# Query and key projections of the second block in Strassen's seven-product form

## The chip, the cores and the metric

The kernel runs as one program on one core of a Trainium2 chip. The metric is the device time of one execution in microseconds (us), lower is better. A core has TensorE (PE, matmuls into PSUM), VectorE (DVE), ScalarE (ACT), GpSimd (POOL) and SyncE (SP, which here only issues loads), each with its own stream of instructions. They wait for each other by semaphores. All data are float32.

## The reference, cut to what matters

The whole program is two blocks: a first one (feed-forward layers, a hybrid attention mixer, an RWKV mixer) on 272 tokens, and a second one of two layers (differential attention, a gated recurrence, a large expert lookup) on 256 tokens. The change touches one matrix product of each layer of the second block, the columns of `w_in` that make `q` and `k`:

```python
def token_mixer(x, w_in, lambda_qk, subln_g, conv_w, ...):
    B, S, _ = x.shape                    # 1, 256, 1024
    m = x @ w_in                         # w_in is 1024 x 7168
    cuts = [ATTN_W, 2 * ATTN_W, 3 * ATTN_W, ...]     # ATTN_W = 1024
    q, k, v, xr, gr, gates = jnp.split(m, cuts, axis=-1)
    q = q.reshape(B, S, ATTN_HEADS, 2, HEAD_DIM)
    k = k.reshape(B, S, ATTN_HEADS, 2, HEAD_DIM)
    ...
    ya = diff_attention(q, k, v, lambda_qk, subln_g, lam_init)
```

In layer 0 the input is the first block's output after its final RMS norm.

## The kernel before

Everything is kept transposed: features on the 128 partitions, tokens along the free dimension. `h` is [128, 8, 256], and `q` and `k` are the first 16 of 48 output tiles `z[:, m, :]` (128 features x 256 tokens). The program is a list of phases (`phase`, L163), each with its own semaphores and a barrier at its end; within a phase every engine runs a stream of its own in the order in which the code is written.

**The phase of the change** (from L2153) makes `q` and `k`, then `v`, and some small constants. The weights of `q` and `k` come in 8 tiles of 1 MB, called tiles 0 to 7 here. One tile holds two output tiles (`h` in the layout), each of 8 blocks of 128 x 128. Two slots (region 0 of `weight_ring`) hold tiles in turn. Tiles 0 and 1 were loaded in the phase before. SyncE runs `w.rest` (L198): before it loads tile n it waits until tile n-2 is done on TensorE. Behind tile 7 it issues, without a wait, the first two tiles of the next phase into region 1. ScalarE issues the weights of `v` (`wv`, four loads of 1 MB) after tiles 0, 2, 4 and 6.

TensorE runs `gemm_pe` (L268): per output tile 8 matmuls, weights stationary, 256 tokens moving, into one of four PSUM banks. VectorE moves each bank to `z` (L2211 in layer 0, with the multiplication by the norm's reciprocal root `rs2`; L2213, a copy, in layer 1). In layer 0 TensorE works on `scaled`, the input without the norm's factor, and VectorE makes the normalised `h` (L2206) ahead of its evictions. Then TensorE makes `v` (L2193) with 32 matmuls of 512 columns in banks 4 to 7.

**A stage that is like the changed one.** `ffn` (L330) of the first block runs in seven-product form already. There, too, a weight tile is cut in four quarters by halves of the inner dimension (`e`) and output tile (`h`), and the tokens in two halves `lo` and `hi`. VectorE makes four sums of weight quarters per tile (L561, L567, L572, L578) and, once, four sums of the input. Seven products of 4 matmuls each go to four banks, three of them onto an earlier one (L407). VectorE adds partials (`second` L652, `third` L656). The last product of a tile goes onto bank 3 and so waits for `third`. That stage has three slots for tiles: SyncE loads tile n when tile n-3 is done (L387). Its fourth run, on 256 tokens, has the shapes of the changed stage.

The lines that set the order of loads in the phase:

```python
# Weights.rest, L203: tile_ready is counted `per` times in a tile
eng.wait_ge(tile_ready, (2 * i + s - 1) * per)
eng.dma_start(self.slot(region, s, wide), tile(2 * i + s)).then_inc(self.landed[region][s], 16)
# ffn, L386: the stage with three slots
for n_ in range(3, KF):
    sp.wait_ge(S.products, PRODUCTS * (n_ - 2))
    load(n_)
```

Of the kernel before, what the change touches and what calls it, by code (L numbers as in the profile page):

```python
# [2063 lines left out]
T2 = SEQ  # L2064
# [35 lines left out]
def second_block(nc, a, w, h, scaled, spare, cst, psum, psum_all):  # L2100

    with ExitStack() as ctx:
# [36 lines left out]
        for l in range(DEPTH):  # L2139
            tile = {n: (lambda i, n=n: a[n][l, i]) for n in ("w_in2", "br_attn", "br_lru", "w_out2", "peer_q")}  # L2140
            with ExitStack() as mixer:
# [12 lines left out]
                with ExitStack():  # L2154
                    wv = area(free, KD, D)
                    with phase(nc, "tile_ready", "bank_free", "vectors", "v_weights", "v_ready", "soft_exp", "soft_log", "lam_sums", "lam_exp",
                               "constants", "root", "h_ready", shared=w.landed[0]) as (block, S):
# [27 lines left out]
                        def _(pe):  # L2185
                            gemm_pe(pe, w, 0, NQK // 2, 2, h if l else scaled, banks[0:4], S.tile_ready, S.bank_free)
# [11 lines left out]
                        def _(dve):  # L2198
                            step = Steps(dve, S.dve_step)
                            step(dve.memset(z[:, :, 0:PADC], 0.0))  # L2200
                            dve.sem_inc(S.bank_free, 4)
                            if l == 0:
                                dve.wait_ge(S.root, 1)
                                step(dve.reciprocal(rs2[:, :], rs2[:, :]))
                                for m in range(KD):
                                    dve.tensor_tensor(h[:, m, :], scaled[:, m, :], rs2[:, :], ALU.mult).then_inc(S.h_ready, 1)  # L2206
                            with dve.Fori(0, NQK // 4) as i:
                                for b in range(4):
                                    dve.wait_ge(S.tile_ready, 4 * i + b + 1)
                                    if l == 0:  # L2210
                                        dve.tensor_tensor(z[:, 4 * i + b, PADC:], banks[b], rs2[:, :], ALU.mult).then_inc(S.bank_free, 1)  # L2211
                                    else:
                                        dve.tensor_copy(z[:, 4 * i + b, PADC:], banks[b]).then_inc(S.bank_free, 1)  # L2213
# [1074 lines left out]
```

## Time and profile before

| | us |
|---|---|
| median of 3 runs | 3508.43 (3508.38 to 3513.5) |
| the profiled execution | 3508.08 |
| its span on the core | 3506.3 |
| TensorE busy | 3179.8 (91%) |
| VectorE busy | 2199.1 (63%) |
| ScalarE busy | 710.7 (20%) |
| weight tile load, 1 MB, issue to landing | 4.8 to 5.1, 6.9 in the phase of the change |

Times in the trace count from the start of the span. The phase of the change stands in it twice: from 1515.9 us (layer 0) and from 2507.8 us (layer 1). One float32 matmul leaves two records in the trace, so 16 matmuls are 32 records. The granted clock is given in shares of 2.4 GHz; 0.50 is 1.2 GHz.

### The profile page before, as it was taken

What the parts mean: (1) busy time and instruction counts of PE and PEld (TensorE: products, weight loads), DVE (VectorE), ACT (ScalarE), POOL (GpSimd) and SP (SyncE); (2) the same over time, 40 slices, a digit from 0 to 9 for tenths busy, and PEclk for the clock granted to TensorE, in tenths of its full rate; (3) what the DMA queues carried; (4) which work ended last, traced back from release to release, by engine and by line L of the source; (5) the groups of instructions that cost most, each with busy time, mean ns of one, the idle gap of its engine ahead of it and who ended that gap; (6) DMA issues with size and microseconds to landing.
All of it is one profiled execution on the core that took longest, in us unless ns stands there. A gap on an engine that the chain in (4) does not pass through costs nothing. (4 is left out here: it accounts for less than half of the span.)

```text
span 3506.3 us, 54158 instructions
## 1 busy us (share of the span) xinstructions
PE 3179.8 (91%) x20154; PEld 2378.5 (68%) x20154; DVE 2199.1 (63%) x5583; ACT 710.7 (20%) x1749; POOL 595.9 (17%) x516
## 2 busy tenths in 40 slices
PE   8999889999989999999998978887899988888887
PEld 8997479999968979987885433343578864344433
DVE  7843648778676548732447777776414468677775
ACT  1110321111131211101322222222212322222222
POOL 0000000000000000000004544444100035444442
PEclk9999599999999999999998999999999999999988
DMA  5443014454412014452349999999634479999997
GB/s 188 161 167 121 1 61 157 161 180 173 141 58 88 4 73 169 161 203 84 120 192 389 421 421 422 422 421 422 274 128 157 168 289 421 421 422 422 422 422 329
DMA packets 116002, 829.00 MB, mean 236 GB/s; under 512 B 12784, under 2 KB 14320, under 8 KB 17424
## 3 DMA queue, kind: packets, MB, share of 16 engines
q0 software_dynamic: 73728, 536.90, 36.8%
q1 hardware_dynamic: 39488, 273.59, 21.4%
q10 hardware_dynamic: 2576, 15.59, 1.3%
q8 instruction: 146, 2.39, 0.3%
q14 instruction: 64, 0.52, 0.0%
HBM read 824.99 MB, written 1.05 MB: 236 GB/s over the span
## 5 line engine op out<-in xcount | busy, mean ns | idle before, releaser
L3013 PE MATMUL psum_all<-expert_rows,const_sb 128*128 128x512 f32 x2048 | 963.7, 628 | 186.1 <-ACT const_sb L2925 185.0
L2612 POOL DMA_INDIRECT expert_rows<-in_peer_uv_dram,head_experts x512 | 595.7, 1164 | 2865.6 <-issue 1944.4
L3013 PEld LDWEIGHTS psum_all<-expert_rows,const_sb 128*128 128x128 f32 x2048 | 401.4, 200 | 730.7 <-issue 468.7
L2764 DVE CUSTOM_DVE_ANT_0 expert_rows<-expert_rows,xn 128x1024 f32<-128x1024 f32 x512 | 616.7, 1223 | 263.2 <-DMA expert_rows<-in_peer_uv_dram,head_experts 259.2
L2268 PE MATMUL psum_all<-x,weight_ring 128*128 128x256 f32 x1024 | 228.6, 381 | 0.0
L2925 ACT ACTIVATE const_sb<-cst,head_weights 128x128 f32<-128x128 f32 x496 | 158.6, 390 | 324.4 <-DVE head_weights L2775 299.9
L2268 PEld LDWEIGHTS psum_all<-x,weight_ring 128*128 128x128 f32 x1024 | 191.7, 190 | 28.8 <-issue 3.5
L407 PE MATMUL psum_all<-xn,weight_ring 128*128 128x136 f32 (+1 forms) x1408 | 193.5, 281 | 15.4 <-PEq L174 9.5
L407 PEld LDWEIGHTS psum_all<-xn,weight_ring 128*128 128x128 f32 x1408 | 177.9, 193 | 16.2 <-DMA weight_ring<-in_ffn_in_dram 9.5
L280 PE MATMUL psum_all<-xn,weight_ring 128*128 128x272 f32 (+1 forms) x640 | 147.7, 394 | 2.5 <-DVE expert_rows L2211 1.4
L407 PE MATMUL psum_all<-xn,weight_sums 128*128 128x136 f32 (+1 forms) x1056 | 143.5, 279 | 0.6 <-DVEq L631 0.6
L280 PEld LDWEIGHTS psum_all<-xn,weight_ring 128*128 128x128 f32 x640 | 123.4, 193 | 26.4 <-DVE expert_rows L2211 2.2
L2921 ACT ACTIVATE dots<-dots 128x4 f32<-128x4 f32 x124 | 25.4, 205 | 560.5 <-DVE dots L2764 560.5
L407 PE MATMUL psum_all<-input_sums,weight_sums 128*128 128x136 f32 (+1 forms) x1056 | 133.2, 279 | 0.1
L407 PEld LDWEIGHTS psum_all<-xn,weight_sums 128*128 128x128 f32 x1056 | 131.8, 192 | 1.0 <-issue 1.0
L407 PEld LDWEIGHTS psum_all<-input_sums,weight_sums 128*128 128x128 f32 x1056 | 127.2, 192 | 0.4 <-issue 0.4
L516 ACT ACTIVATE gate<-gate 128x272 f32<-128x272 f32 (+1 forms) x88 | 37.5, 427 | 359.4 <-DVE gate L601 359.4
L561 DVE TENSOR_TENSOR weight_sums<-weight_ring 128x512 f32<-128x512 f32 (+1 forms) x102 | 68.4, 671 | 59.1 <-PE psum_all L407 55.7
L407 PE MATMUL psum_all<-hidden,weight_ring 128*128 128x136 f32 (+1 forms) x704 | 88.6, 278 | 0.0
L2995 PE MATMUL psum_all<-x,weight_ring 128*128 128x256 f32 x384 | 84.8, 379 | 0.0
L407 PEld LDWEIGHTS psum_all<-hidden,weight_ring 128*128 128x128 f32 x704 | 84.5, 190 | 0.0
L2995 PEld LDWEIGHTS psum_all<-x,weight_ring 128*128 128x128 f32 x384 | 73.0, 190 | 15.0 <-issue 5.7
(579 smaller groups left out, 4806.8 us busy)
## 6 DMA issues: line engine op xcount, KB each, us to landing
weight_ring<-in_ffn_in_dram SPq DMA_DIRECT2D x88, 1024.0 KB, 4.9
weight_ring<-in_w_in_dram SPq DMA_DIRECT2D x48, 1024.0 KB, 4.8
weight_ring<-in_ffn_out_dram SPq DMA_DIRECT2D x32, 1024.0 KB, 5.1
weight_ring<-in_ffn_out_dram SPq DMA_DIRECT2D x16, 768.0 KB, 4.3
weight_ring<-in_hyb_in_dram SPq DMA_DIRECT2D x12, 1024.0 KB, 4.9
weight_ring<-in_peer_q_dram SPq DMA_DIRECT2D x12, 1024.0 KB
expert_rows<-in_w_v_dram ACTq DMA_DIRECT2D x8, 1024.0 KB
weight_ring<-in_br_attn_dram SPq DMA_DIRECT2D x8, 1024.0 KB, 7.2
```

The costliest lines, as they stand in the source:

```text
L280: mm = pe.matmul(banks[s * halves + h], wt[:, h, k, :], rhs[:, k, :], start=(k == 0), stop=(k == ktiles - 1))
L407: mm = pe.matmul(out, left(j), right(j), start=first and j == js[0], stop=end and j == js[-1], skip_group_check=onto)
L516: act.activation(gate[:, p % 2, :], gate[:, p % 2, :], ACT.Silu).then_inc(S.gate_ready, 1)
L561: dve.tensor_tensor(ws[:, 0], wt[:, 1, :, 0, :], wt[:, 1, :, 1, :], ALU.add).then_inc(S.weight_sums, 1)
L2268: mm = pe.matmul(late_bank(t)[:, half * T2:(half + 1) * T2], wt[:, half, k, :], h[:, k, :], start=(k == 0), stop=(k == KD - 1))
L2612: pool.indirect_dma_start(out=rows[:, j, :], out_offset=None, in_=a["peer_uv"], in_offset=bass.IndirectOffsetOnAxis(ap=idx[:, n, j:j + 1], ...
L2764: dve.tensor_tensor_reduce(row, row, xt[:, n, :], 1.0, 0.0, ALU.mult, ALU.add, dots[:, n, j:j + 1]).then_inc(S.dotted, 1)
L2921: act.activation(dots[:, n, at], dots[:, n, at], ACT.Gelu_apprx_tanh).then_inc(S.gelus, 1)
L2925: act.activation(diag[:, j, :], ident, ACT.Copy, scale=wts[:, n, j:j + 1]).then_inc(S.diagonals, 1)
L2995: mm = pe.matmul(query_bank[:, c, :], wt[:, c, k, :], h[:, k, :], start=(k == 0), stop=(k == KD - 1))
L3013: mm = pe.matmul(sums(n, half), diag[:, j, :], rows[:, j, D + half * 512:D + (half + 1) * 512], start=False, stop=last and j == TOPK - 1)
```

## The change

TensorE no longer runs `gemm_pe` for the query and key tiles. For each weight tile p it now runs seven products of four matmuls, 128 tokens wide, 28 matmuls where 16 of 256 stood. VectorE makes the four weight sums of tile p+1 while tile p is on TensorE, four input sums once, and the partials. ScalarE copies two banks per tile to SBUF, and issues the `wv` loads behind its copies of tiles 0, 2, 4 and 6. The banks are used in two sets of four (`quad`). The factor `rs2` of layer 0 is applied to two finished output tiles at once (`scale_pair`), and `h` is made two tiles at a time in steps 2 to 5. `w.rest` is called with the new counter (7 per tile), its wait stays two tiles back. TensorE waits for all evictions before `v`. Loops on TensorE and VectorE are written out.

```diff
-                            w.rest(sp, 0, tile["w_in2"], W2, NQK // 2, S.tile_ready, 2)
+                            w.rest(sp, 0, tile["w_in2"], W2, QK, S.products, PRODUCTS)
...
-                            for k in range(0, KD, 2):
-                                act.wait_ge(S.tile_ready, 2 * k + 2)
-                                act.dma_start(wv[:, k:k + 2, :], a["w_v2"][l][:, k:k + 2, :]).then_inc(S.v_weights, 16)
+                            for p in range(QK):
+                                act.wait_ge(S.products, PRODUCTS * p + 1)
+                                if p >= 2:
+                                    act.wait_ge(S.second, p - 1)
+                                act.activation(part[:, P1, p % 2, :], quad(p)[0], ACT.Copy).then_inc(S.copied, 1)
+                                act.wait_ge(S.products, PRODUCTS * p + 2)
+                                if p >= 2:
+                                    act.wait_ge(S.fourth, p - 1)
+                                act.activation(part[:, P5, p % 2, :], quad(p)[1], ACT.Copy).then_inc(S.copied, 1)
+                                if p % 2 == 0:
+                                    act.dma_start(wv[:, p:p + 2, :], a["w_v2"][l][:, p:p + 2, :]).then_inc(S.v_weights, 16)
...
-                            gemm_pe(pe, w, 0, NQK // 2, 2, h if l else scaled, banks[0:4], S.tile_ready, S.bank_free)
+                            for p in range(QK):
+                                bank, wt, ws = quad(p), raw(p), wsum[:, p % 2]
+                                pe.wait_ge(w.landed[0][p % 2], 16 * (p // 2 + 1))
+                                if p >= 2:
+                                    pe.wait_ge(S.taken, 3 * (p - 1))
+                                product(bank[0], lambda j: wt[:, 0, j, 0, :], lambda j: x_in[:, j, 0, lo])
+                                pe.wait_ge(S.weight_sums, 4 * p + 1)
...
+                                product(bank[1], lambda j: ws[:, 0, j, :], lambda j: tin[:, 0, j, :])
...
+                                product(bank[2], lambda j: ws[:, 1, j, :], lambda j: tin[:, 1, j, :])
...
+                                product(bank[3], lambda j: ws[:, 2, j, :], lambda j: tin[:, 2, j, :])
+                                pe.wait_ge(S.copied, 2 * p + 1)
+                                product(bank[0], lambda j: wt[:, 0, j, 1, :], lambda j: x_in[:, j, 1, lo], onto=True)
+                                pe.wait_ge(S.copied, 2 * p + 2)
+                                pe.wait_ge(S.weight_sums, 4 * p + 4)
+                                product(bank[1], lambda j: ws[:, 3, j, :], lambda j: x_in[:, j, 1, hi], onto=True)
+                                pe.wait_ge(S.third, p + 1)
...
+                                product(bank[3], lambda j: wt[:, 1, j, 1, :], lambda j: tin[:, 3, j, :], onto=True)
+                            pe.wait_ge(S.taken, 3 * QK)
...
+                            def weight_sum(p, n):
+                                wt, ws = raw(p), wsum[:, p % 2]
+                                if n == 0:
+                                    dve.wait_ge(w.landed[0][p % 2], 16 * (p // 2 + 1))
...
+                            for n in range(4):
+                                weight_sum(0, n)
+                                input_sum(n)
+                            second_part(0)
+                            third_part(0)
                             step(dve.memset(z[:, :, 0:PADC], 0.0))
...
-                            with dve.Fori(0, NQK // 4) as i:
...
+                            for p in range(QK):
+                                if p + 1 < QK:
+                                    weight_sum(p + 1, 0)
+                                    weight_sum(p + 1, 1)
+                                if p:
+                                    second_part(p)
+                                if p + 1 < QK:
+                                    weight_sum(p + 1, 2)
+                                if p:
+                                    third_part(p)
+                                if p + 1 < QK:
+                                    weight_sum(p + 1, 3)
+                                take(p)
+                                if l == 0:
+                                    scale_pair(p)
```

On VectorE, the loop of layer 0 before (one pass evicts four output tiles, that is two weight tiles; `expert_rows` is the arena in which `z` lies, and `rs` is `rs2`):

```order
L2207 ISA
L2211 ISA
L2211 TENSOR_TENSOR expert_rows<-psum_all,rs 128x256
L2209 REGISTER_ALU
L2211 ISA
L2211 TENSOR_TENSOR expert_rows<-psum_all,rs 128x256
L2209 REGISTER_ALU
```

And after, one step of layer 0 (here p = 1) in the numbering of the changed kernel: L2266 the weight sums of tile p+1, L2280 `second`, L2286 `third`, L2292 to L2299 the evictions, L2306 the scaling:

```order
L2266 TENSOR_TENSOR expert_rows<-weight_ring 128x512
L2266 TENSOR_TENSOR expert_rows<-expert_rows,weight_ring 128x512
L2280 TENSOR_TENSOR expert_rows<-expert_rows,psum_all 128x128
L2266 TENSOR_TENSOR expert_rows<-weight_ring 128x512
L2286 TENSOR_TENSOR expert_rows<-expert_rows,psum_all 128x128
L2266 TENSOR_TENSOR expert_rows<-weight_ring,expert_rows 128x512
L2292 COPY expert_rows<-psum_all 128x128
L2294 TENSOR_TENSOR expert_rows<-expert_rows,psum_all 128x128
L2297 TENSOR_TENSOR expert_rows<-expert_rows 128x128
L2299 TENSOR_TENSOR expert_rows<-expert_rows,psum_all 128x128
L2306 TENSOR_TENSOR expert_rows<-expert_rows,rs 128x2x256
```

Where two evictions per weight tile stood, there are ten instructions and a scaling, and the first sum of the next weight tile stands ahead of both partials of this one.

On TensorE, the same place before (one pass of the loop, two weight tiles):

```order
L276 ISA
L280 MATMUL psum_all<-xn,weight_ring 128x256 x8
L276 REGISTER_ALU
L280 MATMUL psum_all<-xn,weight_ring 128x256 x8
L276 ISA
L280 MATMUL psum_all<-xn,weight_ring 128x256 x8
L276 REGISTER_ALU
L280 MATMUL psum_all<-xn,weight_ring 128x256 x8
```

And after, one weight tile (products on raw weights name `weight_ring`, those on sums only `expert_rows`, where the sums lie):

```order
L2209 MATMUL psum_all<-xn,weight_ring 128x128 x4
L2209 MATMUL psum_all<-expert_rows 128x128 x12
L2209 MATMUL psum_all<-xn,weight_ring 128x128 x4
L2209 MATMUL psum_all<-xn,expert_rows 128x128 x4
L2209 MATMUL psum_all<-expert_rows,weight_ring 128x128 x4
```

The first line, the three products on sums, and two products onto banks 0 and 1 come first. The last line is the product onto bank 3, which stands behind the wait for `third`.

## Rows read from the trace of the kernel before

**Rows 1.** Slices: both stages, and feed-forward; busy us by engine, clock, DMA.
```profile
core 0: us, PE busy (x) PEld busy (x) DVE busy (x) ACT busy (x) POOL busy (x), PEclk, DMA share, GB/s
1337.00:1357.00 20.00, 20.00 (x181) 20.00 (x180) 17.09 (x46) 3.25 (x11) 0.00 (x0) 1.00 0.48 171
1515.60:1575.20 59.60, 57.46 (x256) 49.43 (x257) 10.99 (x25) 6.08 (x8) 0.00 (x0) 0.97 0.61 226
2507.80:2568.70 60.90, 58.82 (x258) 50.29 (x259) 6.54 (x16) 4.47 (x6) 0.00 (x0) 0.96 0.61 227
```

**Rows 2.** Waits, 1510 to 1620 us: total us, times, longest.
```profile
DVE expert_rows L2211 <- PE psum_all L280: 47.6, 15, 4.0
...
PE psum_all L280 <- DVE expert_rows L2211: 1.4, 2, 0.7
```

**Rows 3.** Timeline of both stages: start us, duration, engine, line, operation [idle before <-releaser].
```profile
1515.93 15.18 PEld L280 LDWEIGHTS psum_all<-xn,weight_ring 128*128 128x128 f32 x64 [1.09 <-DVEq L2201]
...
1528.22 0.42 DVE L2211 TENSOR_TENSOR expert_rows<-psum_all,rs 128x256 f32 x1 [3.02 <-PE psum_all L280]
1531.67 0.42 DVE L2211 TENSOR_TENSOR expert_rows<-psum_all,rs 128x256 f32 x1 [3.03 <-PE psum_all L280]
...
1532.23 4.83 PEld L280 LDWEIGHTS psum_all<-xn,weight_ring 128*128 128x128 f32 x23 [1.12 <-DVE expert_rows L2211]
...
1575.17 0.41 PEld L2193 LDWEIGHTS psum_all<-expert_rows,x 128*128 128x128 f32 x2
...
2507.78 10.28 PEld L280 LDWEIGHTS psum_all<-x,weight_ring 128*128 128x128 f32 x38 [2.67 <-DVEq L2201]
...
2568.00 0.41 PEld L2193 LDWEIGHTS psum_all<-expert_rows,x 128*128 128x128 f32 x2
```

**Rows 4.** Timeline of the feed-forward stage at the border of two tiles.
```profile
1353.44 0.97 PEld L407 LDWEIGHTS psum_all<-input_sums,weight_ring 128*128 128x128 f32 x8
...
1354.33 0.97 PEld L407 LDWEIGHTS psum_all<-xn,weight_ring 128*128 128x128 f32 x8
...
1354.64 0.33 SPq L382 DMA_DIRECT2D weight_ring<-in_ffn_in_dram  x1
```

**Rows 5.** Loads (us to landing last), then slices of one load issued at 1531.70.
```profile
weight_ring<-in_ffn_in_dram SPq DMA_DIRECT2D x88, 1024.0 KB, 4.9
...
weight_ring<-in_w_in_dram SPq DMA_DIRECT2D x8, 1024.0 KB, 6.9
...
1532.00:1533.00 1.00, 0.76 (x4) 0.69 (x5) 0.10 (x1) 0.00 (x0) 0.00 (x0) 1.00 0.40 66
...
1535.00:1536.00 1.00, 1.00 (x6) 0.88 (x5) 0.00 (x0) 0.00 (x0) 0.00 (x0) 1.00 0.78 328
```

**Rows 6.** Timeline of the feed-forward stage's first tile, fourth run.
```profile
1302.04 1.08 PEld L407 LDWEIGHTS psum_all<-xn,weight_ring 128*128 128x128 f32 x8
...
1307.08 0.69 DVE L561 TENSOR_TENSOR weight_sums<-weight_ring 128x512 f32<-128x512 f32 x1
...
1309.21 0.28 DVE L656 TENSOR_TENSOR partial<-partial,psum_all 128x128 f32<-128x128 f32 x1
...
1309.54 0.97 PEld L407 LDWEIGHTS psum_all<-input_sums,weight_ring 128*128 128x128 f32 x8 [1.13 <-DVE partial L656]
...
1310.43 0.75 PEld L407 LDWEIGHTS psum_all<-xn,weight_ring 128*128 128x128 f32 x6
```

**Rows 7.** TensorE's idle stretches (timeline), and slices with the granted clock.
```profile
1264.02 1.34 PE L261 MATMUL psum_all<-rw_inverse,early_cst 16*128 16x256 f32 x5 [2.31 <-DVE rw_inverse L2039]
...
1266.00:1267.00 1.00, 1.00 (x6) 0.74 (x5) 0.97 (x3) 0.00 (x0) 0.00 (x0) 0.71 0.00 0
...
1273.00:1274.00 1.00, 1.00 (x6) 0.83 (x5) 0.00 (x0) 0.00 (x0) 0.00 (x0) 0.88 0.00 0
...
1301.32 0.67 PE L231 MATMUL psum_all<-norm_sums,cst 128*128 128x256 f32 x2 [2.43 <-PEq L171]
...
1304.00:1305.00 1.00, 0.95 (x9) 0.79 (x9) 0.85 (x3) 0.74 (x2) 0.00 (x0) 1.00 1.02 434
...
1851.16 1.19 PE L3045 MATMUL psum_all<-x,expert_rows 128*128 128x128 f32 x4 [4.06 <-ACT x L2882]
...
1850.00:1851.00 1.00, 0.00 (x0) 0.00 (x0) 0.96 (x4) 0.38 (x2) 0.75 (x1) 0.55 0.93 352
```

More of the change, by code:

```diff
@@ L2155, in second_block @@
                     wv = area(free, KD, D)
-                    with phase(nc, "tile_ready", "bank_free", "vectors", "v_weights", "v_ready", "soft_exp", "soft_log", "lam_sums", "lam_exp",
+                    QK, KP, HALF, PRODUCTS = NQK // 2, KD // 2, T2 // 2, 7
+                    lo, hi = slice(0, HALF), slice(HALF, T2)
+                    beside = free + KD * D
+                    wsum = arena[:, beside:beside + 2 * 4 * KP * P].rearrange("p (b s j m) -> p b s j m", b=2, s=4, j=KP)
+                    beside += 2 * 4 * KP * P
+                    tin = arena[:, beside:beside + 4 * KP * HALF].rearrange("p (s j t) -> p s j t", s=4, j=KP)
+                    beside += 4 * KP * HALF
+                    part = arena[:, beside:beside + 4 * 2 * HALF].rearrange("p (q b t) -> p q b t", q=4, b=2)
+                    P1, P5, U2, U3 = range(4)
+                    x_in = (h if l else scaled).rearrange("p (j e) t -> p j e t", e=2)
+                    raw = lambda p: w.slot(0, p % 2, W2).rearrange("p (h j e m) -> p h j e m", h=2, j=KP, e=2)
+                    quad = lambda p: [psum[4 * (p % 2) + i][:, 0:HALF] for i in range(4)]
+                    with phase(nc, "products", "weight_sums", "input_sums", "copied", "second", "third", "fourth", "taken", "scaled_out", "vectors", "v_weights", "v_ready", "soft_exp", "soft_log", "lam_sums", "lam_exp",
                                "constants", "root", "h_ready", shared=w.landed[0]) as (block, S):
@@ L2185, in _, with product @@
                         def _(pe):
[L2186 removed]
+                            def product(out, left, right, onto=False):
+                                for j in range(KP):
+                                    mm = pe.matmul(out, left(j), right(j), start=j == 0 and not onto, stop=j == KP - 1, skip_group_check=onto)
+                                mm.then_inc(S.products, 1)
+                            for p in range(QK):
[5 more added lines that the diff above has]
+                                pe.wait_ge(S.weight_sums, 4 * p + 1)
+                                if p == 0:
+                                    pe.wait_ge(S.input_sums, 1)
+                                product(bank[1], lambda j: ws[:, 0, j, :], lambda j: tin[:, 0, j, :])
+                                pe.wait_ge(S.weight_sums, 4 * p + 2)
+                                if p == 0:
+                                    pe.wait_ge(S.input_sums, 2)
+                                product(bank[2], lambda j: ws[:, 1, j, :], lambda j: tin[:, 1, j, :])
+                                pe.wait_ge(S.weight_sums, 4 * p + 3)
+                                if p == 0:
+                                    pe.wait_ge(S.input_sums, 3)
+                                if p == 1 and l == 0:
+                                    pe.wait_ge(S.root, 1)
+                                product(bank[3], lambda j: ws[:, 2, j, :], lambda j: tin[:, 2, j, :])
[5 more added lines that the diff above has]
+                                pe.wait_ge(S.third, p + 1)
+                                if p == 0:
+                                    pe.wait_ge(S.input_sums, 4)
+                                product(bank[3], lambda j: wt[:, 1, j, 1, :], lambda j: tin[:, 3, j, :], onto=True)
@@ new lines, in second_part, with third_part @@
+                            def second_part(p):
+                                dve.wait_ge(S.products, PRODUCTS * p + 3)
+                                dve.wait_ge(S.copied, 2 * p + 1)
+                                dve.tensor_tensor(part[:, U2, p % 2, :], part[:, P1, p % 2, :], quad(p)[2], ALU.add).then_inc(S.second, 1)
+                            def third_part(p):
+                                dve.wait_ge(S.products, PRODUCTS * p + 4)
+                                dve.wait_ge(S.second, p + 1)
+                                dve.tensor_tensor(part[:, U3, p % 2, :], part[:, U2, p % 2, :], quad(p)[3], ALU.add).then_inc(S.third, 1)
```

43 lines of the change are left out of this document (34 added, 9 removed).

## Prediction

> **What bounds the kernel now.** I first read the slices of the two stages that the change rewrites, the query and key projections of layer 0 and layer 1 of the second block [rows 1]. TensorE is busy for 57.46 of 59.6 us and 58.82 of 60.9 us, while VectorE works for 10.99 and 6.54 us: TensorE sets these stages. The list of waits agrees, since VectorE's evictions wait 47.6 us for TensorE and TensorE waits for them only 1.4 us in all [rows 2]. What comes before and behind is a serial chain with barriers around each phase, so whatever TensorE gains or loses here until it starts the value projection (L2193) moves the end of the kernel by as much. I therefore price the stage from TensorE's first weight load to the first of L2193: 1515.93 to 1575.17, 59.24 us, and 2507.78 to 2568.00, 60.22 us [rows 3]. A weight tile (two output tiles, 16 matmuls 256 wide) takes two halves of 3.45 us (from 1528.22 to 1531.67), 6.90 us. The remaining 4 to 5 us per stage are a first tile at the half clock (mean granted clock 0.97 and 0.96 [rows 1]) and a stop of about 1 us before tiles 2, 4 and 6, of which the restart at 1532.23 is one [rows 3].
>
> **The change, part by part.**
>
> *The arithmetic.* Each weight tile becomes 7 products of 4 matmuls 128 wide. The feed-forward stage of the first block already runs this form with the same shapes, and there one product lasts 0.89 us (1353.44 to 1354.33 [rows 4]). Seven make 6.25 us where 6.90 stood: 0.65 us less per tile, 16 tiles, a gain of 10.4 us if TensorE were still the bound. The feed-forward stage shows that this can be had: 20.00 us busy in 20.00 us [rows 1].
>
> *The loads.* This is where the two stages part. The feed-forward stage loads tile n when tile n-3 is done, into a third slot. The helper `rest` that stays here loads tile p+1 when tile p-1 is done, that is, at the start of tile p. SyncE issues 0.31 us after the product that releases it has given way to the next (1354.33 to 1354.64 [rows 4]), and a 1 MB tile lands 4.9 us after its issue [rows 5]. Before, nothing but TensorE waited for it, and only at the end of a 6.9 us tile. Now VectorE needs it for the first weight sum of tile p+1.
>
> *VectorE's order.* In each step stands: sums 0 and 1 of tile p+1, partial `second` of tile p, sum 2 of p+1, partial `third` of p, sum 3, evictions of p. TensorE's last product of tile p waits for `third`. So the wait for the weights of p+1 stands in front of work that tile p itself needs. VectorE is free early: after the last eviction it has the scaling of two output tiles and two multiplications, each no longer than the 0.69 us of the 512-element sum [rows 6], so about 2 us, hidden in the 5.2 us until the landing. From the landing on, the feed-forward stage shows the same chain without a stop: first sum at 1307.08, `third` at 1309.21, the released weight load at 1309.54 [rows 6]. That is 2.13 + 0.33 = 2.46 us, then 0.89 us for the product. A tile thus lasts 0.31 + 4.9 + 2.46 + 0.89 = 8.56 us, and TensorE, done with six products after 5.36 us, stands idle for 2.3 us of them.
>
> *Other traffic.* ScalarE issues the value weights (1 MB each) in tiles 0, 2, 4 and 6, after its second copy, some 2 us behind SyncE's load of the next tile. For tiles 2, 4 and 6 the two overlap. The bounds are 4.9 us (alone) and 6.9 us, the median of the before stage, where both start together [rows 5]. Alone, most bytes come after the first microsecond (66 GB/s at 1532, 328 GB/s at 1535 [rows 5]), so roughly half the tile still has to share. I take the middle, 5.85 us: 9.5 us per tile. Tile 0 collides with nothing, since tile 1 is there already.
>
> *First and last tile.* The feed-forward stage runs its tile 0, with input sums between the weight sums, from 1302.04 to 1310.43, 8.39 us [rows 6]. Here VectorE reaches the two partials 1.5 us earlier, but TensorE begins at half clock, as before. I keep 8.4 us for both layers; 7.0 and 9.5 are the bounds. The reciprocal of the norm now follows the partials and delays the first sum of tile 1, but tile 1 ends by the landing of tile 2 in any case. Tile 7 has no next tile, 6.25 us. The value projection now waits for all evictions, the last of them behind the last product: VectorE's eviction, about 0.3 us, and twice a signal; I take 0.7 us.
>
> *Sum without the clock.* 8.4 + 3 x 8.56 + 3 x 9.5 + 6.25 + 0.7 = 69.5 us per layer. Against 59.24 and 60.22 that is +10.3 and +9.3 us, together +19.6 us. The ScalarE copies (about 0.3 us each) run beside products 2 to 4. The normalised `h`, now made in steps 2 to 5, is there long before L2193. Both cost nothing. The order of loads on SyncE and of the memset is unchanged in effect.
>
> *The clock.* Each layer gets six idle stretches of 2.3 to 3.3 us on TensorE, once per tile. Such stretches have gone both ways: after 2.31 us of idling before 1264.02 the granted clock fell to 0.50 (1.2 GHz) at 1266.4 and came back at 1273.2; after 2.43 us before 1301.32 it stayed 1.00 (2.4 GHz); in the 4.06 us before 1851.16 it fell [rows 7]. One fall costs at least the product that follows at half pace, 0.9 us, and up to about 1.5 us once the slack of the next tile is used. Bounds: no fall, and 12 falls x 1.5 = 18 us. I take every second stretch, 6 x 1.0 = 6 us.
>
> So the stages cost +25.6 us: 3508.1 us, the profiled execution's own time (the median of the runs is 3508.4, no difference here), becomes **3534 us**.
>
> Of the landing, the trace gives 4.9 us for 1 MB [rows 5]. The Trainium skill (DMA: Bandwidth & Descriptors, Anatomy of one DMA — SWDGE (gpsimd) path) fits a transfer as 2.0 us plus its bytes at 436 GB/s, which is 4.4 us for this tile. By that the sum would come out about 6 us lower (12 tiles x 0.5 us); the fit is for another path of issue, so I keep the row.
>
> **The rivals.**
>
> *Rival A, faster: the wait for the next tile does not hold the partials back.* This would be so if VectorE got past a waiting sum, or if the weights were early. Then TensorE is the bound: 8.4 + 7 x 6.25 + 0.7 = 52.9 us per layer, against 59.24 and 60.22: -13.7 us, 3494 us. For it speaks the feed-forward stage, with the same VectorE order and no stop [rows 1]; against it, that stage's third slot, and that every VectorE row of the trace starts in program order [rows 6]. The deciding point is a landing within 2.6 us of a tile's start (6.25 - 0.89 - 2.46 = 2.9, less 0.31 for the issue), and the rows say 4.9.
> The Trainium skill (TensorE: Matmul & The Clock Gate, Architectural detail: the array is 16× 32×32, not 1× 128×128) calls VectorE's queue a strict first-in-first-out; by that rule Rival A falls and the forecast's wait stands, and the trace's order agrees [rows 6].
>
> *Rival B, no change: the stall is only partly there.* Tiles of 7.2 us in the mean would give 8.4 + 6 x 7.2 + 6.95 = 58.6 us, level with before. It needs landings near 3.3 us, when the data alone come over more than 3 us. Little speaks for it.
>
> *Rival C, much slower: the gaps keep the clock down for good.* With 7 products of 1.79 us a tile lasts 12.5 us, a layer 8 x 12.5 + 0.7 = 100.7 us, together +82 us, 3590 us. Against it: at half pace TensorE no longer idles, and in each case of the trace steady work brought the clock back within 7 us [rows 7].
>
> **How the numbers follow.** Forecast (the landing of the next tile sets the tile, some clock falls) 0.86, Rival A 0.07, Rival B 0.04, Rival C 0.03. About 0.2%, 7 us, is what a measurement of this kernel can tell from no change. Rival A is faster by more than that, B within it, the forecast and C slower: 0.07, 0.04, 0.89. The low end: no fall (-6), even tiles at 5.2 us landing (-4), first tiles 1.2 us shorter (-2.4): about 3521; I take 3519. The high end: 12 falls at 1.5 (+12), even landings at 6.9 (+6): 3552. The range 3519 to 3552 leaves out the rivals and the tails of the forecast, about 2 in 10.
>
> **What would show it.** In the profile after, TensorE should be busy about 50 us of some 71 in each of the stages, with one gap per tile in front of the last product, released by VectorE's third partial. VectorE's first weight sum should show idle time released by the weight DMA, some 3 us each in six steps per layer. Successive SyncE loads should stand 8.5 to 10 us apart, where they stand 7 to 7.8 now. Odd tiles should be about 1 us shorter than even ones. The clock should show single falls. Proof against me would be tile steps near 6.3 us (Rival A), or an idle VectorE with TensorE solid at 0.50 (Rival C). If the gaps are there but the landing is not the releaser, the step on the loads is wrong.

## The result, and the profile after

The changed kernel takes 3525.1 us (median of 5 runs, 3523.0 to 3529.1) where the kernel before takes 3508.4: a ratio of 1.005, 95% interval 1.0039 to 1.006. It is 16.6 us slower; the forecast had 25.6. The profiled execution is one of the slower of its runs, 3528.1 us with a span of 3526.3 against 3508.1 with 3506.3, so 20.0 us have to be found in the trace.

In the changed kernel L2209 is the product, L2266 the weight sum, L2280 and L2286 are the partials `second` and `third`, L2292 to L2299 the evictions, L2248 the value projection. The ends of both stages on the timeline (start us, duration, engine, line, operation, idle before and its releaser):

```profile
1518.11 0.47 PEld L2209 LDWEIGHTS psum_all<-xn,weight_ring 128*128 128x128 f32 x2 [0.69 <-issue]
...
1584.65 0.30 PEld L2248 LDWEIGHTS psum_all<-expert_rows,x 128*128 128x128 f32 x2 [0.57 <-DVE expert_rows L2299]
...
2516.37 0.50 PEld L2209 LDWEIGHTS psum_all<-x,weight_ring 128*128 128x128 f32 x2 [2.29 <-issue]
...
2588.73 0.30 PEld L2248 LDWEIGHTS psum_all<-expert_rows,x 128*128 128x128 f32 x2 [0.57 <-DVE expert_rows L2299]
```

That is 66.5 and 72.4 us where [rows 3] has 59.24 and 60.22: +7.3 and +12.1, together 19.4 of the 20.0 us. The rest of the program did not take part. The slices over the same stretches, beside [rows 1] (PE, PEld, DVE, ACT and POOL busy, granted clock, DMA share, GB/s):

```profile
1518.10:1584.60 66.50, 58.37 (x448) 57.06 (x448) 43.10 (x101) 10.48 (x24) 0.00 (x0) 0.90 0.56 201
2516.40:2588.70 72.30, 60.35 (x448) 59.02 (x448) 33.93 (x86) 8.81 (x22) 0.00 (x0) 0.87 0.52 185
```

TensorE now idles for 8.1 and 12.0 us, and its granted clock in the mean is 0.90 and 0.87 (0.97 and 0.96 before). The list of waits tells who is waited for (total us, times, longest), first in layer 0, then in layer 1:

```profile
DVE expert_rows L2266 <- DMA weight_ring<-in_w_in_dram: 18.3, 6, 4.0
...
PE psum_all L2209 <- DVE expert_rows L2286: 7.8, 6, 2.2
...
DVE expert_rows L2266 <- DMA weight_ring<-in_w_in_dram: 29.4, 6, 6.5
...
PE psum_all L2209 <- DVE expert_rows L2286: 11.6, 6, 3.9
```

Where [rows 2] had VectorE waiting for TensorE, VectorE's first weight sum now waits for the weights in six tiles per layer, and TensorE waits six times for `third`. In layer 1 one wait of each kind stands out, 6.5 and 3.9 us. Tile 1 of layer 0 on the timeline:

```profile
1525.98 0.97 PEld L2209 LDWEIGHTS psum_all<-xn,weight_ring 128*128 128x128 f32 x8
...
1526.43 9.03 SPq L204 DMA_DIRECT2D weight_ring<-in_w_in_dram  x2
...
1531.31 0.69 DVE L2266 TENSOR_TENSOR expert_rows<-weight_ring 128x512 f32<-128x512 f32 x1 [1.28 <-DMA weight_ring<-in_w_in_dram]
1532.04 0.69 DVE L2266 TENSOR_TENSOR expert_rows<-expert_rows,weight_ring 128x512 f32<-128x512 f32 x1
1532.65 0.28 DVE L2280 TENSOR_TENSOR expert_rows<-expert_rows,psum_all 128x128 f32<-128x128 f32 x1
1532.85 0.68 DVE L2266 TENSOR_TENSOR expert_rows<-weight_ring 128x512 f32<-128x512 f32 x1
1533.45 0.28 DVE L2286 TENSOR_TENSOR expert_rows<-expert_rows,psum_all 128x128 f32<-128x128 f32 x1
...
1533.78 0.97 PEld L2209 LDWEIGHTS psum_all<-expert_rows,weight_ring 128*128 128x128 f32 x8 [2.36 <-DVE expert_rows L2286]
...
1534.67 1.30 PEld L2209 LDWEIGHTS psum_all<-xn,weight_ring 128*128 128x128 f32 x8
```

This is a closed chain: tile start to SyncE's issue 0.45 us, issue to first sum 4.88, first sum to released weight load 2.47, late product 0.89, which ends the tile (1534.67) and releases the next load. Together 8.69 us. From the start of tile 1 to that of tile 7 the mean tile is 8.63 us in layer 0 (1525.98 to 1577.74) and 9.25 us in layer 1 (2525.14 to 2580.64). What lengthens layer 1 stands in its tile 2 (timeline, then slices, in which the last three numbers are clock, DMA share and GB/s):

```profile
2534.20 0.34 SPq L204 DMA_DIRECT2D weight_ring<-in_w_in_dram  x1
2535.84 0.33 ACTq L2191 DMA_DIRECT2D expert_rows<-in_w_v_dram  x1
2540.79 0.69 DVE L2266 TENSOR_TENSOR expert_rows<-weight_ring 128x512 f32<-128x512 f32 x1 [6.45 <-DMA weight_ring<-in_w_in_dram]
...
2543.26 2.07 PE L2209 MATMUL psum_all<-expert_rows,weight_ring 128*128 128x128 f32 x8 [3.89 <-DVE expert_rows L2286]
...
2545.51 0.33 SPq L204 DMA_DIRECT2D weight_ring<-in_w_in_dram  x1
```

```profile
2541.00:2542.00 1.00, 0.00 (x0) 0.00 (x0) 0.97 (x2) 0.00 (x0) 0.00 (x0) 1.00 0.51 213
2542.00:2543.00 1.00, 0.00 (x0) 0.00 (x0) 1.00 (x4) 0.00 (x0) 0.00 (x0) 0.58 0.04 16
2543.00:2544.00 1.00, 0.74 (x3) 0.74 (x4) 1.00 (x5) 0.00 (x0) 0.00 (x0) 0.50 0.00 0
```

The load needed 6.59 us from its issue to the first sum (a value load had started 1.6 us behind it), TensorE idled for 3.89 us, the granted clock went to 0.50 (1.2 GHz) early in the slice from 2542, and the late product lasted 2.07 us instead of 1.16. From one load to the next went 11.31 us. It is the only tile with both so long a landing and a late product wholly at the half clock.

### The profile page after: what moved, and what is told of

Its sections match the earlier page's. It is cut to its first block and busy times, and to the rows that moved or that the text cites. A ratio compares the mean times of both kernels' runs of the same rounds, so it can differ in the third digit from the quotient of the medians.

```text
span 3526.3 us, 55094 instructions
## 1 busy us (share of the span) xinstructions
PE 3179.5 (90%) x20538; PEld 2393.7 (68%) x20538; DVE 2259.8 (64%) x5727; ACT 720.3 (20%) x1781; POOL 601.3 (17%) x516
## 3 DMA queue, kind: packets, MB, share of 16 engines
HBM read 824.99 MB, written 1.05 MB: 234 GB/s over the span
## 5 line engine op out<-in xcount | busy, mean ns | idle before, releaser
L407 PEld LDWEIGHTS psum_all<-xn,weight_ring 128*128 128x128 f32 x1408 | 177.9, 193 | 16.5 <-DMA weight_ring<-in_ffn_in_dram 9.5
L280 PE MATMUL psum_all<-xn,weight_ring 128*128 128x272 f32 x384 | 91.2, 402 | 0.0
L280 PEld LDWEIGHTS psum_all<-xn,weight_ring 128*128 128x128 f32 x384 | 74.8, 195 | 15.9
```

The lines of the kernel that those rows point to most:

```text
L280: mm = pe.matmul(banks[s * halves + h], wt[:, h, k, :], rhs[:, k, :], start=(k == 0), stop=(k == ktiles - 1))
L407: mm = pe.matmul(out, left(j), right(j), start=first and j == js[0], stop=end and j == js[-1], skip_group_check=onto)
```

## The experiments

**1. The wait, taken out in two ways.** My theory: the wait for tile p+1 stands in front of the partials of tile p. The rival: the seven products, the sums and the evictions cost more than they save, wherever they stand. The first kernel changes the order of VectorE alone:

```diff
-                                if p + 1 < QK:
-                                    weight_sum(p + 1, 0)
-                                    weight_sum(p + 1, 1)
                                 if p:
                                     second_part(p)
-                                if p + 1 < QK:
-                                    weight_sum(p + 1, 2)
-                                if p:
                                     third_part(p)
                                 if p + 1 < QK:
-                                    weight_sum(p + 1, 3)
+                                    for n in range(4):
+                                        weight_sum(p + 1, n)
```

> The changed kernel with one thing moved: on VectorE both partials of tile p stand ahead of the four weight sums of tile p+1. Loads and slots as in the change. Theory (the wait for the next tile's weights stands in front of work that this tile needs): tiles fall from 8.6 us to 6.25-6.4 us, each stage to about 53 us, the kernel to about 3494 us, some 14 us under the kernel before and 30 under the changed one. Rival (the work itself is too dear: 28 narrow matmuls, sums and partials per tile): the order of the same instructions changes little, tiles stay above 8 us, time 3518 us or more. Rival (the clock falls are the cost): the idle stretches vanish with the wait, so the time falls too, but by no more than the falls cost, 6 us, to about 3518 us.

Measured: 3494.0 us (3492.6 to 3494.8), 0.996 of before (0.9948 to 0.9973). The timeline of its tile 1:

```profile
1529.33 0.28 DVE L2280 TENSOR_TENSOR expert_rows<-expert_rows,psum_all 128x128 f32<-128x128 f32 x1
...
1529.71 0.29 DVE L2286 TENSOR_TENSOR expert_rows<-expert_rows,psum_all 128x128 f32<-128x128 f32 x1
...
1530.50 0.69 DVE L2266 TENSOR_TENSOR expert_rows<-weight_ring 128x512 f32<-128x512 f32 x1 [0.51 <-DMA weight_ring<-in_w_in_dram]
1530.73 0.97 PEld L2209 LDWEIGHTS psum_all<-expert_rows,weight_ring 128*128 128x128 f32 x8
```

VectorE still waits for the weights, but `third` is done by then and the late product follows without a gap. SyncE's loads stand 6.25 us apart (1525.82, 1532.08, 1538.33 and so on), which is seven products.

The second keeps VectorE's order and loads a tile earlier, into a third slot (the kernel has the space at `EXTRA`):

```diff
+                    slot_at = lambda p: EXTRA if p % 3 == 2 else p % 3 * SLOT
...
-                            w.rest(sp, 0, tile["w_in2"], W2, QK, S.products, PRODUCTS)
+                            for p in range(2, QK):
+                                if p > 2:
+                                    sp.wait_ge(S.products, PRODUCTS * (p - 2))
+                                sp.dma_start(w.ring[:, slot_at(p):slot_at(p) + W2], tile["w_in2"](p)).then_inc(landed(S, p)[0], 16)
...
```

Left out are the lines by which TensorE and VectorE find the slot of a tile and wait for its load.

> The changed kernel with a third slot for weight tiles, as the feed-forward stage has it: tile 2 is loaded at once, tile n when tile n-3 is done. VectorE's order as in the change. Theory: the first sum of tile p+1 finds its weights, tiles 6.25-6.4 us, the kernel about 3494 us, like the run with the partials first, by another way. Rival (too much work): 3518 us or more. Rival (contention with the value weights sets the tile): no change in odd tiles, a gain only in even ones, about 3518 us.

Measured: 3495.1 us, 0.9963 (0.995 to 0.9976). The third has both edits:

> Partials first and third slot together. Theory: either one alone takes away the whole stall, so both together give the same as each, 3492 to 3496 us. Rival (each takes away half, by different waits): clearly below both single runs, by 3 us or more.

Measured: 3495.0 us, 0.997 (0.9954 to 0.9987); nothing is added. Eleven of its twelve executions took 3489.7 to 3495.9 us, and one 3527.8, of which no trace was kept. Either edit alone turns +16.6 us into -13 to -14, so the whole loss hangs on the wait that both take away, and the rival falls.

**2. The wait kept, the sums left out.** VectorE waits as in the changed kernel, but only tile 0's sums are made and the products of tiles 1 to 7 use these; q and k are therefore not the reference's.

```diff
-                                bank, wt, ws = quad(p), raw(p), wsum[:, p % 2]
+                                bank, wt, ws = quad(p), raw(p), wsum[:, 0]
...
-                                dve.tensor_tensor(ws[:, n], one, two, ALU.subtract if n else ALU.add).then_inc(S.weight_sums, 1)
+                                if p == 0:
+                                    dve.tensor_tensor(ws[:, n], one, two, ALU.subtract if n else ALU.add).then_inc(S.weight_sums, 1)
+                                else:
+                                    dve.sem_inc(S.weight_sums, 1)
```

> The changed kernel without the weight sums of tiles 1 to 7 (TensorE uses the sums of tile 0, so q and k are not what the reference asks for); VectorE still waits for the weights of tile p+1 at the same place. Theory (landing, then VectorE's chain, then one product, add up): the chain from landing to the last product shrinks from 2.46 us to about 0.8-1.0 us, tiles to 0.31 + 4.8 + 0.9 + 0.89 = 6.9 us, the kernel to about 3506 us, still with a short idle stretch in each of six tiles. Rival (VectorE's work is the bound, the wait is not): with the sums gone tiles fall to 6.25 us without any stop, 3494 us.

Measured: 3509.8 us (3501.6 to 3512.4), 1.0004 (0.9995 to 1.0013), 4 us over what I expected; the profiled execution, from which the rows below are, took 3504.7. Its late products in layer 0:

```profile
1536.79 1.16 PE L2209 MATMUL psum_all<-expert_rows,weight_ring 128*128 128x128 f32 x8 [0.82 <-DVE expert_rows L2289]
...
1543.83 1.16 PE L2209 MATMUL psum_all<-expert_rows,weight_ring 128*128 128x128 f32 x8 [0.53 <-DVE expert_rows L2289]
```

The stop is there without a single sum, shorter. Loads stand 7.28 us apart in the mean in layer 0 and 7.23 in layer 1, so of the 8.63 us of a tile in layer 0 the sums that stand between landing and `third` make 1.35, and the 1 us that is left over 6.25 is the wait by itself.

**3. The load one product later.** If the chain from load to load is closed, each 0.89 us put into it must come out at the end, 12 times.

```diff
-                            w.rest(sp, 0, tile["w_in2"], W2, QK, S.products, PRODUCTS)
+                            for p in range(2, QK):
+                                sp.wait_ge(S.products, PRODUCTS * (p - 1) + 1)
+                                sp.dma_start(w.slot(0, p % 2, W2), tile["w_in2"](p)).then_inc(w.landed[0][p % 2], 16)
```

> The changed kernel with each load of tiles 2 to 7 issued one product later (SyncE waits for the first product of tile p, too). Theory (release, landing, VectorE's chain and one product add up to the tile): each of the six tiles 1 to 6 per layer grows by the 0.89 us of a product, 8.6 to 9.5 us, 12 x 0.89 = 10.7 us in all: about 3536 us. The idle stretches grow to 3.2 us and more clock falls come inside them, so up to 4 us more. Rival (VectorE's or TensorE's work sets the tile): the loads were early enough before, nothing changes, 3525 us.

Measured: 3545.5 us (3542.5 to 3549.6), 1.0105 (1.0089 to 1.012): 20.4 us over the changed kernel, twice what I expected. Timeline and slices of its tile 2 in layer 0:

```profile
1543.13 0.69 DVE L2268 TENSOR_TENSOR expert_rows<-weight_ring 128x512 f32<-128x512 f32 x1 [6.74 <-DMA weight_ring<-in_w_in_dram]
...
1545.61 2.08 PE L2211 MATMUL psum_all<-expert_rows,weight_ring 128*128 128x128 f32 x8 [3.47 <-DVE expert_rows L2288]
1547.47 1.53 PE L2211 MATMUL psum_all<-xn,weight_ring 128*128 128x128 f32 x8
```

```profile
1544.00:1545.00 1.00, 0.00 (x0) 0.00 (x0) 1.00 (x3) 0.00 (x0) 0.00 (x0) 1.00 0.08 33
1545.00:1546.00 1.00, 0.39 (x2) 0.40 (x3) 1.00 (x3) 0.00 (x0) 0.00 (x0) 0.53 0.00 0
1546.00:1547.00 1.00, 1.00 (x6) 1.00 (x6) 0.75 (x4) 0.00 (x0) 0.00 (x0) 0.50 0.00 0
```

TensorE's gaps have a mean of 2.9 us (1.8 to 4.9; 1.6 in the changed kernel), and the clock falls more often: five of the twelve late products last 2.08 us and four more 1.35 to 1.89, and the product behind, at the half clock too, is in the chain here. Whether the surplus is the clock was still to be shown; experiment 5 does it.

**4. Contention with the value loads.** First I moved all four to the start of the phase, ahead of ScalarE's wait for its vectors:

```diff
+                            for k in range(0, KD, 2):
+                                act.dma_start(wv[:, k:k + 2, :], a["w_v2"][l][:, k:k + 2, :]).then_inc(S.v_weights, 16)
                             act.wait_ge(S.vectors, 16)
...
-                                if p % 2 == 0:
-                                    act.dma_start(wv[:, p:p + 2, :], a["w_v2"][l][:, p:p + 2, :]).then_inc(S.v_weights, 16)
```

> The changed kernel with all four loads of the value weights issued at the start of the phase, where no weight tile is in flight. Theory (contention with them was over-priced in the prediction): landings of all tiles at 4.8 us, the one late landing of layer 1 (6.6 us) gone, the time 0 to 4 us lower, 3521 to 3525 us. Rival (the contention costs near a microsecond in each of six tiles, as predicted): 5 to 7 us lower, below 3520 us.

Measured: 3532.7 us, 1.0071 (1.0058 to 1.0085), 7.7 us above the top of what I expected. What I had overlooked, on the timeline of layer 1:

```profile
2519.82 2.02 ACTq L2181 DMA_DIRECT2D expert_rows<-in_w_v_dram  x4
2520.26 0.33 SPq L2172 DMA_DIRECT2D vec_sb<-in_vec_dram  x1
2527.58 0.28 ACT L2187 ACTIVATE expert_rows<-psum_all 128x128 f32<-128x128 f32 x1 [8.27 <-DMA vec_sb<-in_vec_dram]
```

The small load of vectors landed 7 us after its issue, among 4 MB of value weights, and ScalarE's first copy, for which the fifth product waits, came late. In layer 0 the four loads were still coming in when SyncE issued its first weight load, which took 6.71 us. So the time prices that, and not what I asked. The other eleven weight loads, with no value load near them, took 4.74 to 4.94 us from issue to first sum, but for one of 5.50, to which I come back at the end. The second attempt takes eight half loads, each issued after the sixth product of its tile, when the tile's weights have landed:

```diff
-                                if p % 2 == 0:
-                                    act.dma_start(wv[:, p:p + 2, :], a["w_v2"][l][:, p:p + 2, :]).then_inc(S.v_weights, 16)
+                                if p:
+                                    act.wait_ge(S.products, PRODUCTS * p + 6)
+                                for k in ((0, 1), (2,), (3,), (4,), (5,), (6,), (7,), ())[p]:
+                                    act.dma_start(wv[:, k:k + 1, :], a["w_v2"][l][:, k:k + 1, :]).then_inc(S.v_weights, 16)
...
```

The line that is left out lets TensorE wait for eight loads instead of four.

> The changed kernel with the value weights brought in by eight loads of half a megabyte instead of four of one, one per tile and issued only once the sixth product of the tile is done, which is about when the tile's weights have landed; in the changed kernel a load of one megabyte starts 1.6 to 3 us behind the weight load of every even tile. It prices contention. If the value-weight loads cost the changed kernel anything, every weight load now takes 4.7 to 5.0 us from issue to the first sum that waits for it, and the longer one of layer 1 (6.59 us) goes: 3523 us, 2 us below the changed kernel, and 12 us below it if contention cost the 0.95 us per even tile that the prediction put in. If it cost nothing, 3525. If a load that is still running when the next weight load is issued is what costs, some landings stay at 5.5 us or more.

Measured: 3528.9 us (3526.2 to 3532.5), 1.0061 (1.0047 to 1.0075); its profiled execution took 3526.2, 1.9 us less than that of the changed kernel. So in time it shows no gain. In the trace ten of twelve weight loads took 4.66 to 4.84 us from issue to first sum, and the undisturbed tiles 8.5 us. The two longer ones, 5.37 and 6.52 us, were issued 2.2 and 1.5 us behind a half load; the longest on the timeline:

```profile
2566.15 0.33 ACTq L2193 DMA_DIRECT2D expert_rows<-in_w_v_dram  x1
2567.61 0.33 SPq L204 DMA_DIRECT2D weight_ring<-in_w_in_dram  x1
...
2574.13 0.69 DVE L2268 TENSOR_TENSOR expert_rows<-weight_ring 128x512 f32<-128x512 f32 x1 [6.38 <-DMA weight_ring<-in_w_in_dram]
```

All twelve together took 0.9 us less than in the changed kernel (59.3 against 60.1). Why the time doesn't fall with them is in the trace: five late products are slowed by the clock (1.38 to 2.08 us), where the changed kernel has two, and that takes 2 us more.

**5. The clock.** TensorE is kept at work in the gap by extra matmuls that nobody reads, before the wait for `third`. First 8 of them in the changed kernel, where they also wait for the evictions of the tile before:

```diff
+                                if 0 < p < QK - 1:
+                                    pe.wait_ge(S.taken, 3 * p)
+                                    for j in range(2 * KP):
+                                        pe.matmul(psum[4 * ((p + 1) % 2)][:, 256:384], wt[:, 0, j % KP, 0, :], x_in[:, j % KP, 0, lo], start=False, stop=False, skip_group_check=True)
                                 pe.wait_ge(S.third, p + 1)
```

> The changed kernel with eight extra matmuls of 128 columns (1.79 us at full clock, results never read) in front of TensorE's wait for the third partial in tiles 1 to 6. They fit into the idle stretch of 2.3 us and keep TensorE at work there. Theory (a fall comes after the late product and is hidden by the next tile's own slack): clock at 1.00 in tiles 1 to 6, time lower by 0 to 3 us only, 3522 to 3525 us. Rival (the falls are a real term, as predicted, 6 us): 3519 us or less.

Measured: 3527.2 us, 1.005 (1.0036 to 1.0063). No gain. The clock stayed at 1.00 apart from the start of each stage and one fall at 1544, but two weight loads took 6.45 and 6.01 us, and the tiles lasted 9.1 and 8.9 us in the mean, against 8.6 and 9.25. Behind the fall at 1544 the extra matmuls themselves ended late and made their tile 9.67 us, some 1.1 too long, and the twelve landings took 0.5 us more than in the changed kernel. So the falls of the clock in the changed kernel are worth nothing that can be measured in the time; a gain of 2 us or so would be hidden here. Then 16 of them, with the late loads of experiment 3, where the chain should feel the clock most:

> The changed kernel with each weight load issued one product later, as in the run of 3545.5 us, and with 16 extra matmuls that nobody reads, issued in TensorE's idle stretch ahead of the seventh product of tiles 1 to 6. That run was 20.4 us over the changed kernel where 12 products of 0.89 us make 10.7. Theory: the surplus of 9.7 us is the lower clock, which there lies in the late product and in the first product of the next tile, and both are now in the chain that ends with the next load; with TensorE kept at work it goes, late products last 0.89 to 1.0 us, 3536 us (3533 to 3539). Rival: the surplus is not the clock (longer landings, or the chain itself), and it stays at 3545, or rises if the extra matmuls stand in the way of the seventh product.

Measured: 3540.3 us (3533.7 to 3541.5), 1.0085. This lies between theory and rival. The timeline of its tile 1:

```profile
1532.86 3.74 PE L2242 MATMUL psum_all<-xn,weight_ring 128*128 128x128 f32 x32
1533.45 0.69 DVE L2272 TENSOR_TENSOR expert_rows<-weight_ring 128x512 f32<-128x512 f32 x1 [2.02 <-DMA weight_ring<-in_w_in_dram]
...
1536.43 1.06 PE L2211 MATMUL psum_all<-expert_rows,weight_ring 128*128 128x128 f32 x8
```

The late product has no idle time before it: the extra matmuls end after `third`, so they set the tile, 9.83 us. With 10 of them:

> The run with the late loads and 16 extra matmuls again, with 10 of them. There the 16 took 3.65 us (32 instructions) where the gap had 2.7, so they ended after the partial sum that the seventh product waits for: a tile took 9.83 us, where 8.61 and one product of 0.89 us make 9.50, and the time was 3540.3. Ten take 2.3 us and end before it. Theory, that what the late loads cost beyond 12 products is the lower clock: tiles of 9.5 us in both layers, late products of 0.89 to 1.06 us, 3536 us. Rival, that the surplus over 3536 is something else that the extra matmuls don't touch: 3540 or more, as before.

Measured: 3530.9 us (3528.6 to 3531.6), 1.0064 (1.005 to 1.0077).

```profile
1556.66 2.40 PE L2242 MATMUL psum_all<-xn,weight_ring 128*128 128x128 f32 x20
1557.04 0.69 DVE L2272 TENSOR_TENSOR expert_rows<-weight_ring 128x512 f32<-128x512 f32 x1 [3.85 <-DMA weight_ring<-in_w_in_dram]
...
1559.51 1.16 PE L2211 MATMUL psum_all<-expert_rows,weight_ring 128*128 128x128 f32 x8 [0.45 <-DVE expert_rows L2292]
```

All twelve late products last 1.16 us or less and the tile is 9.36 us in both layers (loads from 1524.32 to 1571.13 and from 2528.16 to 2574.94, five tiles each). That is 14.6 us less than the same loads with an idle TensorE, and the only edit is work for TensorE: the surplus of experiment 3 was the clock, but not to the last microsecond. In the two traces both stages together take 158.1 us without the extra matmuls and 141.6 with them, and of these 16.5 us two long landings without them (6.05 and 6.85 us, where with them none is over 5) make 2.9. The rest, some 13.6, goes with the clock, which falls nine times in the one and, but for the start of each stage, never in the other. (The run with 16 lay 9.4 us higher, of which the longer tiles make 12 x 0.47 = 5.6 and one landing of 6.37 us some 1.6; the rest I did not trace.) I had expected 3536, since I had counted the late product onto 8.61 us. Against the undisturbed 8.5 us of the run with half loads the tile is longer by the one product of 0.89; over the changed kernel only 5.8 us remain, because that kernel's own mean (8.94) already holds long landings and slow products.

## Why the prediction was right, and what was too large

*The mechanism* held at every step. VectorE's order holds the partials back until the next weights land; the two edits of experiment 1 show it, and Rival A's price, 3494, is what they measure. As predicted there is one gap per tile before the last product, released by `third`, and VectorE's idle time is released by the weight DMA in six steps per layer (18.3 and 29.4 us).

*The tile.* Predicted 0.31 + 4.9 + 2.46 + 0.89 = 8.56 us; measured in tile 1: 0.45 + 4.88 + 2.47 + 0.89 = 8.69, and 8.63 in the mean of layer 0. The feed-forward rows [rows 4, 6] carried over to 0.01 us in the chain and the product; SyncE's issue takes 0.14 us longer, 1.7 us in twelve tiles. Experiment 3 shows that the chain is closed. The estimate of 4.4 us for the landing, from the fit in the Trainium skill (DMA: Bandwidth & Descriptors, Anatomy of one DMA — SWDGE (gpsimd) path), is lower than every one measured from issue to first sum: 4.65 us at least, and 4.8 as a rule. The fit is for loads that GpSimd issues, and these are SyncE's, so no run here tests it.

*Tile 0 and the end.* 8.4 us predicted, 7.87 and 8.77 measured. Behind tile 7's seven products (6.25 us) 0.7 us were predicted and 0.66 came in layer 0 (1577.74 to 1584.65 is 6.91); in layer 1 the half clock made it 8.09 together.

*Contention: too large.* This is the first term that was wrong in size. I had given the three even tiles of each layer 0.95 us each, by the middle between two rows, as though two loads in flight always share. In layer 0 they took 4.88, 4.82 and 4.77 us from issue to first sum, no more than the odd ones; in layer 1 6.59, 5.10 and 5.02. Over the 4.9 us that I started from that is together 1.8 us where 5.7 stood. A possible part of the reason, argued and not shown: TensorE was at half clock at the start of tiles 2, 4 and 6 of layer 0, so that ScalarE's copies, and with them the value loads, came 3 us behind the weight load instead of 1.6. My sign "odd tiles about 1 us shorter" was thus wrong in layer 0: the loads stand 8.69, 8.68, 8.56, 8.63 and 8.62 us apart.

*The clock: too large.* I had counted six falls at 1.0 us. The trace has six (1535, 1552, 1569, 2542, 2562 and 2579), but four begin only after the late product, and what they slow is covered by the next gap: before the late products of tiles 2, 4 and 6 of layer 0 TensorE then idles for only about 0.5 us instead of 2.1. Just two falls lie in a late product (2543.26 and 2579.32, 2.07 and 1.74 us long), which is 0.9 and 0.6 us more than the usual 1.16; the second also slows tile 7, which with its end lasts 8.09 us instead of 6.91. That makes 2.7 us of the 6. I had seen that slack, but as something that a fall exceeds; it swallows four of the six whole. Experiment 5 does not contradict this, since a TensorE kept busy gained nothing that shows in the time. Where the chain takes in more of TensorE, as in experiment 3, its more frequent falls cost most of the 14.6 us.

The clock also spoils another of my signs. I expected TensorE busy for some 50 us of 71; it was busy for 58.4 of 66.5 and 60.4 of 72.3, since a product at the half clock keeps it busy longer (2.07 us at 2543.26 instead of 1.16). So the idle time is 20 us in both stages together, not 42, though the tiles are about as long as predicted. TensorE's idle time alone understates the wait: to take the wait away gave 31 us back in experiment 1.

*The account.* For both stages 139.0 + 6 us were predicted and 138.9 found in the profiled execution, 6.1 less: the twelve middle tiles 7.1 less (107.3 against 108.4 + 6), tile 0 of both layers together 0.2 less, the ends 1.1 more. In the middle tiles landings are 4.4 us and the clock 4.5 us under what I had put in, and the issues 1.7 over it, so a part of my error cancels. The median run is 3 us below the profiled one, which makes up the rest of the 9 us between 3534 and 3525; why is not seen in one trace.

*The rivals.* A: its condition did not hold, its price did. B would have needed tiles of 7.2 us (and so landings near 3.5 us, not 3.3 as I wrote); only the kernel without sums has them (7.25), and it stands level with before, as that sum said. C: the clock came back every time.

## What to carry to other kernels

A wait costs by what is queued behind it on its engine: put work whose inputs are ready ahead of a wait for a later tile, and, as in experiment 1, a load that lands 5 us after its issue costs nothing. When a stage is rewritten so that another engine becomes the first user of a load, the prefetch distance must be worked out anew; the seven products gained 14 us here as soon as either the order or the distance was right (the order alone needs no memory). A chain that closes on itself (load, first use, last use, next load) gives the time of a tile to about 0.1 us by adding four rows, while contention and clock belong in a sum only for the part that lies in this chain.

## What I had not expected of the hardware

Two loads in flight mostly did not disturb each other. In the traces of five kernels (the changed one and those of experiments 3 and 5) there are 27 weight loads of 1 MB with a value load of 1 MB issued 0.9 to 1.7 us behind: 20 took 4.65 to 5.11 us from issue to first sum, 7 took 5.5 to 6.85. The delay between them doesn't tell the two kinds apart (0.9 us behind, all six took 4.65 to 4.90 in the last run, but one took 6.85 in experiment 3). Of the other 33 weight loads of tiles 2 to 7 in these kernels (three of them in the changed kernel, with a value load 3 us behind) none took more than 4.98, so a second load belongs to the long landings, but it is not needed for one. The 5.50 us of the first run of experiment 4 came with nothing else in flight; from 2558 to 2564 the DMA engines moved 1.07 MB in all, of which this load is 1.05 (timeline of its layer 1):

```profile
2558.47 0.33 SPq L204 DMA_DIRECT2D weight_ring<-in_w_in_dram  x1
...
2563.97 0.69 DVE L2266 TENSOR_TENSOR expert_rows<-weight_ring 128x512 f32<-128x512 f32 x1 [5.36 <-DMA weight_ring<-in_w_in_dram]
```

What decides it stays open.

The clock fell to 0.50 after gaps of 2 us in some tiles and not in others, sometimes 0.4 us into the late product (2579), sometimes only in the product behind it (1535). In layer 1 of the first run of experiment 4 it stayed at 1.00 after gaps of 2.09 and 2.15 us and fell after the next one, of 2.03; no run here says which gap does it.
